# Exponentials of the chunk-wise key decays taken by ScalarE from the cumulated logs, with the block end as bias

## The chip, the cores and the metric

One core of one Trainium2 chip runs the whole program, two layers of a decoder step. The metric is the device time of one execution in microseconds. The kernel before takes 2090.56 us, the median of 3 runs (2089.39 to 2090.63).

## The reference, cut to what matters

Two of the three token mixers of each layer are gated linear attention: four GLA heads of 32 features and four HGRN2 heads of 64. Each is evaluated chunk by chunk from the cumulated logs `b` of the gates:

```python
b = jnp.cumsum(gc, axis=1)
decay = jnp.exp(jnp.where(causal, b[:, :, None] - b[:, None, :], -jnp.inf))
A = jnp.einsum('btshk,bshk->btsh', decay * qc[:, :, None], kc)
o = (jnp.einsum('btsh,bshv->bthv', A, vc)
     + jnp.einsum('bthk,bhkv->bthv', qc * jnp.exp(b), S))
b_last = b[:, -1]
S = (jnp.exp(b_last)[..., None] * S
     + jnp.einsum('bshk,bshv->bhkv', kc * jnp.exp(b_last[:, None] - b), vc))
```

There are 512 prompt positions and 8 samples of 8 positions (576 columns in the kernel). The exponent of a decay is never positive: the kernel, too, only takes exponentials of a later log less an earlier one.

## The kernel before, in words

**Layout.** Features lie on the 128 partitions, positions along the free dimension. `B`, `Q` and `K` hold the cumulated logs, the queries and the keys of three sets of 128 features, `ct` = 0 (the four GLA heads), 1 and 2 (two HGRN2 heads each). The prompt is cut into TT = 4 chunks of 128 positions, each chunk into NBLK = 8 blocks of BLK = 16.

**Across blocks.** For a query in block i of a chunk and a key in an earlier block, the decay is split at the end of block i-1: exp(b_query - b_end) goes to the query (item `qt`), exp(b_end - b_key) to the key (items `kt` 1 to 7, item i for the first 16 i positions of each chunk). TensorE multiplies the two (L1360). Other items serve the state (`eb`, `kd`), the samples (`sj`), and pairs inside a block (`h8`, `h4`, `pj`).

**One item through three engines.** Each set has NI = 17 items (`ITEMS`, in order `eb`, `kd`, `qt`, `kt` 1 to 7, then `sj`, `h8`, `h4`, `pj` 0 to 3). An item goes through one of three buffers of 576 columns, `Dr`, used in turn. GpSimd writes a difference of logs into it (`differences`, from L694), ScalarE turns it into an exponential in place (`exps`, L985), VectorE multiplies it with keys or queries into the operand that TensorE reads (`terms`, from L1909; `kt` at L1943) and signals `term_ready`. GpSimd waits for `term_ready` of the item three before, since that had the same buffer. `eb` needs no difference: ScalarE reads `B` itself (L967).

For `qt` GpSimd makes four differences (L716) and VectorE eight products: one with the queries (L1931) and seven that spread the result by head (L1935). `term_ready` comes with the last.

**Who does what in which order.** Every engine runs its own program in order; semaphores join them. `FIRST` is `eb` to `kt` 7, `REST` the other seven.

- GpSimd: `FIRST` of set 0; then for each set `REST` of the set, `FIRST` of the next set, and one product L754 for each head of the set (values spread over samples by a mask, 64 x 512, for the sample state). For set 0, `kt` item i is preceded by a memset of the unused part of the key tile (L706). L754 of head h waits until TensorE has used that of head h-2, and, for odd heads, until TensorE has used all five in-block products of the set.
- ScalarE: `eb`, `kd`, `qt`, `kt` 1 and 2 of the next set (`FIRST[:5]`), then the copy L1002 of the in-block rows (`E_rows`) out of PSUM, then `kt` 3 to 7 (`FIRST[5:]`).
- VectorE: `FIRST` of the next set in one go, then the masked in-block products of this set (L1985 for the samples, L1993 and L1998 for the prompt), the states (L2001, L2003), and so on.
- TensorE: L1394 sums the `pj` products; after L1002 it spreads the rows (L1403, L1406) and adds the level products (L1413), which L1993 reads; L1429 takes L754's result; L1446 to L1459 are the outputs. Between them stand idle products on constants (L1265).

`hand-off` is used below for the stretch in which set ct+1's `FIRST` is worked through while set ct's attention is finished; there are two in each layer, and an entry before them (set 0's items, with nothing of an earlier set beside them). The entry's TensorE work waits for the sample states, loaded by DMA at L686 and L687.

Of the kernel before, what the change touches and what calls it, by code (L numbers as in the profile page):

```python
# [23 lines left out]
ALU = mybir.AluOpType  # L24
ACT = mybir.ActivationFunctionType
AX = mybir.AxisListType

P = 128
D_MODEL, SEQ, DEPTH, NB, DEC, PAST = 1024, 512, 2, 8, 8, 1024
# [4 lines left out]
TT = SEQ // P  # L34
# [8 lines left out]
BLK = 16  # L43
# [42 lines left out]
NI = len(ITEMS)  # L86
# [2 lines left out]
SOON = 3  # L89
N_ROW = 1 + SUB  # L90
ITEM_AT = {x: n for n, x in enumerate(ITEMS)}


CAP = 160
# [25 lines left out]
CT = 3  # L120
# [90 lines left out]
def build(nc, d):  # L211

    ctx = ExitStack()
    with ctx:
# [92 lines left out]
        Kt = kt_.rearrange("p (i c s) -> p i c s", i=NBLK - 1, c=TT)  # L307
# [364 lines left out]
        def _(pool):  # L672
            pool.wait_ge(rest_in, 16)
            for L in range(DEPTH):
# [18 lines left out]
                def differences(ct, items, L=L):  # L693
                    Bp = B[:, ct, 0:SEQ].rearrange("p (c s) -> p c s", c=TT)  # L694
                    Bs = B[:, ct, SEQ:T].rearrange("p (b s) -> p b s", b=NB)
                    Bb = B[:, ct, 0:SEQ].rearrange("p (n s) -> p n s", s=SUB)
                    for kind, i in items:
                        it = L * CT * NI + ct * NI + ITEM_AT[(kind, i)]
                        if kind == "eb":
                            continue  # L700
                        D = Dr[:, it % 3, :]
                        if it >= 3:
                            pool.wait_ge(term_ready, it - 2)
                        if kind == "kt" and ct == 0:

                            nc.gpsimd.memset(Kt[:, i - 1, :, BLK * i:P], 0.0).then_inc(kt_zero, 1)  # L706
                        Dp = D[:, 0:SEQ].rearrange("p (c s) -> p c s", c=TT)
                        Ds = D[:, SEQ:T].rearrange("p (b s) -> p b s", b=NB)
                        if kind == "kd":
                            nc.gpsimd.tensor_tensor(Dp, Bp[:, :, P - 1:P].to_broadcast([P, TT, P]), Bp, ALU.subtract)  # L710
                            op = nc.gpsimd.tensor_tensor(Ds, Bs[:, :, DEC - 1:DEC].to_broadcast([P, NB, DEC]), Bs, ALU.subtract)
                        elif kind == "qt":
                            for c in range(TT):
                                b1 = Bp[:, c, BLK:P].rearrange("p (n s) -> p n s", s=BLK)
                                r1 = Bp[:, c, 0:P - BLK].rearrange("p (n s) -> p n s", s=BLK)[:, :, BLK - 1:BLK]
                                op = nc.gpsimd.tensor_tensor(  # L716
                                    Dp[:, c, BLK:P].rearrange("p (n s) -> p n s", s=BLK), b1,
                                    r1.to_broadcast([P, NBLK - 1, BLK]), ALU.subtract)
                        elif kind == "kt":
                            w = BLK * i  # L720
                            op = nc.gpsimd.tensor_tensor(Dp[:, :, 0:w], Bp[:, :, w - 1:w].to_broadcast([P, TT, w]),  # L721
                                                         Bp[:, :, 0:w], ALU.subtract)
                        elif kind in ("h8", "h4"):
                            m = 8 if kind == "h8" else 4
                            b2 = B[:, ct, 0:SEQ].rearrange("p (n s) -> p n s", s=2 * m)
                            op = nc.gpsimd.tensor_tensor(D[:, 0:SEQ].rearrange("p (n s) -> p n s", s=2 * m), b2,
                                                         b2[:, :, m - 1:m].to_broadcast([P, SEQ // (2 * m), 2 * m]), ALU.subtract)
                        elif kind == "pj":
                            w = SUB - i
                            op = nc.gpsimd.tensor_tensor(  # L730
                                D[:, 0:SEQ // SUB * w].rearrange("p (n s) -> p n s", s=w), Bb[:, :, i:SUB],
                                Bb[:, :, i:i + 1].to_broadcast([P, SEQ // SUB, w]), ALU.subtract)
                        else:
                            D4 = D[:, 0:SEQ].rearrange("p (b s t) -> p b s t", b=NB, s=DEC)
                            nc.gpsimd.tensor_tensor(D4, Bs.rearrange("p b (o t) -> p b o t", o=1).to_broadcast([P, NB, DEC, DEC]),
                                                    Bs.rearrange("p b (s o) -> p b s o", o=1).to_broadcast([P, NB, DEC, DEC]),
                                                    ALU.subtract).then_inc(raw_diff, 1)
                            pool.wait_ge(raw_diff, CT * L + ct + 1)
                            op = nc.gpsimd.tensor_scalar(D[:, 0:SEQ], D[:, 0:SEQ], 0.0, None, ALU.min)
                        op.then_inc(diff_ready, 1)  # L740
# [113 lines left out]
        def _(act):  # L854
# [30 lines left out]
            for L in range(DEPTH):  # L885
# [72 lines left out]
                def exps(ct, items, L=L):  # L958
                    for kind, i in items:
                        n = L * CT * NI + ct * NI + ITEM_AT[(kind, i)]  # L960
                        D = Dr[:, n % 3, :]
                        if kind == "eb":
                            act.wait_ge(dve_job, (L + 1) * DVE_N[-1])
                            act.wait_ge(pe_job, (L + 1) * NJ)
                            if n >= 3:
                                act.wait_ge(term_ready, n - 2)
                            nc.scalar.activation(D, B[:, ct, :], ACT.Exp).then_inc(exp_ready, 1)  # L967
                            continue
                        act.wait_ge(diff_ready, (L * CT + ct) * (NI - 1) + ITEM_AT[(kind, i)])
                        if kind == "kd":  # L970
                            v = D
                        elif kind == "qt":
                            v = D[:, 0:SEQ].rearrange("p (c s) -> p c s", c=TT)[:, :, BLK:P]
                        elif kind == "kt":
                            v = D[:, 0:SEQ].rearrange("p (c s) -> p c s", c=TT)[:, :, 0:BLK * i]
                        elif kind == "pj":
                            v = D[:, 0:SEQ // SUB * (SUB - i)]
                        elif kind in ("h8", "h4"):
                            m = 8 if kind == "h8" else 4
                            halves = D[:, 0:SEQ].rearrange("p (n b s) -> p n b s", b=2, s=m)  # L980
                            nc.scalar.activation(halves[:, :, 0, :], halves[:, :, 0, :], ACT.Exp, scale=-1.0)
                            v = halves[:, :, 1, :]
                        else:
                            v = D[:, 0:SEQ]
                        nc.scalar.activation(v, v, ACT.Exp).then_inc(exp_ready, 1)  # L985
# [1416 lines left out]
```

## Time and profile before

| | |
|---|---|
| median of 3 runs | 2090.56 us (2089.39 to 2090.63) |
| the profiled execution | 2088.28 us, span 2086.5 us |
| TensorE matmuls | 1953.4 us busy, 94% of the span, 15899 instructions |
| VectorE | 1019.8 us, 49% |
| ScalarE | 828.9 us, 40%, 1193 instructions |
| GpSimd | 274.1 us, 13%, 330 instructions |
| granted TensorE clock, mean | 0.967 of full speed |
| linear attention, layer 0 and 1 | from about 222 to 358 us and from about 1164 to 1303 us |

The time is that of an execution as the device reports it; the span runs from the first to the last instruction of the profile, and 1.8 us lie around it. Rows of a timeline or a chain begin with the start in us from the span's start and the duration in us. A row with `x2` or more merges instructions in a row: its duration is from the first one's start to the last one's end. What stands in brackets is the engine's idle time just before and what ended it. Consecutive instructions of one engine can overlap: the time from start to start is then shorter than a duration.

### The profile page before, as it was taken

Reading aid. Unit: us, or ns where it says so; the run is one execution under the profiler, and the core shown is the slowest. Engines: PE = TensorE matmul, PEld = TensorE weight load, DVE = VectorE, ACT = ScalarE, POOL = GpSimd, SP = SyncE. Lnnn points to the kernel's source line nnn. Section 1 sums busy time; section 2 is a strip of 40 time slices with the busy share of each in tenths; the row PEclk is TensorE's granted clock in tenths of the full one; section 3 lists DMA queues with packets and bytes.
Section 4 is the critical chain, followed back from the end, with each engine's and each line's share of the span. In section 5 each row is a group of like instructions: output and inputs, shape, how many; then the busy total and the mean of one; then the engine's idle time right before and its main releaser. Section 6 shows DMA issues by size and latency. Waiting matters only on the chain.

```text
span 2086.5 us, 37891 instructions
## 1 busy us (share of the span) xinstructions
PE 1953.4 (94%) x15899; PEld 1715.3 (82%) x15899; DVE 1019.8 (49%) x1329; ACT 828.9 (40%) x1193; POOL 274.1 (13%) x330
## 2 busy tenths in 40 slices
PE   7999888889999999999999788989979999999997
PEld 5899777669999999998899777669767777777775
DVE  4144565663433223323234565672336667667664
ACT  3344322452322112222344322461335666556564
POOL 3000543000100000003000443200310110011100
PEclk9999888999999999999999988999979999999999
DMA  4452201954663457321452300962347878778774
GB/s 184 155 199 81 87 1 43 415 232 144 238 241 104 149 211 255 107 73 51 161 201 81 112 2 3 405 282 95 143 161 252 292 262 280 282 267 289 278 265 118
DMA packets 78415, 375.57 MB, mean 180 GB/s; under 512 B 10160, under 2 KB 10576, under 8 KB 69424
## 3 DMA queue, kind: packets, MB, share of 16 engines
q1 hardware_dynamic: 70992, 354.47, 46.2%
q0 software_dynamic: 7296, 19.23, 3.2%
q8 instruction: 101, 1.65, 0.3%
q14 instruction: 26, 0.21, 0.0%
HBM read 357.21 MB, written 84.37 MB: 212 GB/s over the span
## 4 chain that ended last, share of the span: by engine, by line
PE 81%; DVE 8%; ACT 4%; POOL 3%; issue 3%; DMA 2%; SPq 0%; POOLq 0%; ACTq 0%; DVEq 0%
PE ps L1249 37%; PE ps L1723 16%; PE ps L1730 6%; PE ps L1295 5%; PE ps L1243 4%; PE ps L1265 3%; PE ps L1360 1%; DVE expert_weights_lo L2253 1%; ACT expert_weights_hi L1169 1%; POOL scratch L721 1%; PE ps L1394 1%; PE ps L1542 1%; DVE small L2060 1%; DVE scratch L2057 1%; POOL slot_table L804 1%
## 5 line engine op out<-in xcount | busy, mean ns | idle before, releaser
L2253 DVE TENSOR_TENSOR expert_weights_lo<-weight_ring,expert_weights_hi 128x1408 fp32r<-128x1408 f32 (+1 forms) x141 | 203.3, 1475 | 101.8 <-ACT expert_weights_hi L1169 101.3
L1169 ACT ACTIVATE expert_weights_hi<-weight_ring 128x1408 fp32r<-128x1408 f32 (+1 forms) x144 | 178.2, 1262 | 99.2 <-PE ps L1723 99.2
L1249 PE MATMUL ps<-ffn_in_hi,weights_hi 128*128 128x288 f32 x704 | 209.3, 297 | 4.5 <-DVE weights_lo L2130 3.3
L1249 PE MATMUL ps<-ffn_in_lo,weights_hi 128*128 128x288 f32 x704 | 208.4, 296 | 0.0
L1249 PE MATMUL ps<-ffn_in_hi,weights_lo 128*128 128x288 f32 x704 | 207.7, 295 | 0.0
L1249 PE MATMUL ps<-proj_in_hi,proj_weights_hi 128*128 128x288 f32 x608 | 183.8, 302 | 0.0
L1723 PE MATMUL ps<-expert_weights_hi,item_in_hi 128*128 128x352 f32 x512 | 172.4, 337 | 9.1 <-DVE expert_weights_lo L2253 5.5
L1249 PE MATMUL ps<-proj_in_lo,proj_weights_hi 128*128 128x288 f32 x608 | 179.3, 295 | 0.0
L1249 PE MATMUL ps<-proj_in_hi,proj_weights_lo 128*128 128x288 f32 x608 | 178.7, 294 | 0.0
L1723 PE MATMUL ps<-expert_weights_hi,item_in_lo 128*128 128x352 f32 x512 | 167.2, 327 | 0.0
L1723 PE MATMUL ps<-expert_weights_lo,item_in_hi 128*128 128x352 f32 x512 | 166.6, 325 | 0.0
L1265 PE MATMUL ps<-constants 128*128 128x128 f32 x980 | 135.7, 295 | 17.4 <-DMA normed_or_mixed<-s_hgrn 17.4
L1265 PEld LDWEIGHTS ps<-constants 128*128 128x128 f32 x980 | 126.1, 207 | 24.7 <-issue 20.3
L2253 DVE TENSOR_TENSOR expert_weights_lo<-residual,expert_weights_hi 128x1408 fp32r<-128x1408 f32 (+1 forms) x72 | 103.6, 1442 | 80.4 <-ACT expert_weights_hi L1169 80.4
L1249 PEld LDWEIGHTS ps<-ffn_in_hi,weights_hi 128*128 128x128 f32 x704 | 132.6, 188 | 5.2 <-DVE weights_lo L2130 3.8
L2130 DVE TENSOR_TENSOR weights_lo<-weight_ring,weights_hi 128x1024 fp32r<-128x1024 f32 (+1 forms) x60 | 79.8, 1332 | 114.3 <-ACT weights_hi L1119 114.3
L1249 PEld LDWEIGHTS ps<-ffn_in_hi,weights_lo 128*128 128x128 f32 x704 | 133.3, 189 | 0.0
L1249 PEld LDWEIGHTS ps<-ffn_in_lo,weights_hi 128*128 128x128 f32 x704 | 132.8, 189 | 0.0
L1169 ACT ACTIVATE expert_weights_hi<-residual 128x1408 fp32r<-128x1408 f32 (+1 forms) x72 | 88.8, 1234 | 103.5 <-PE ps L1723 103.5
L1723 PEld LDWEIGHTS ps<-expert_weights_hi,item_in_hi 128*128 128x128 f32 x512 | 97.7, 191 | 33.7 <-DVE expert_weights_lo L2253 20.0
L1842 DVE TENSOR_TENSOR proj_weights_lo<-weight_ring,proj_weights_hi 128x1024 fp32r<-128x1024 f32 x54 | 70.2, 1300 | 104.0 <-ACT proj_weights_hi L899 103.9
L1249 PEld LDWEIGHTS ps<-proj_in_hi,proj_weights_hi 128*128 128x128 f32 x608 | 114.0, 187 | 1.8 <-issue 0.8
(348 smaller groups left out, 4410.4 us busy)
## 6 DMA issues: line engine op xcount, KB each, us to landing
weight_ring<-w_gu_moe SPq DMA_DIRECT2D x89, 704.0 KB, 7.3
ok_s<-kcache SPq DMA_DIRECT2D x16, 2032.0 KB, 9.9
ov_s<-vcache SPq DMA_DIRECT2D x16, 2032.0 KB, 10.1
weight_ring<-w_dn_moe SPq DMA_DIRECT2D x55, 512.0 KB, 6.0
residual<-w_gu_moe SPq DMA_DIRECT2D x39, 704.0 KB, 6.9
weight_ring<-w_gu SPq DMA_DIRECT2D x44, 512.0 KB, 4.7
weight_ring<-w_feat SPq DMA_DIRECT2D x38, 512.0 KB, 3.6
residual<-w_dn_moe SPq DMA_DIRECT2D x33, 512.0 KB, 4.2
```

The costliest lines, as they stand in the source:

```text
L721: op = nc.gpsimd.tensor_tensor(Dp[:, :, 0:w], Bp[:, :, w - 1:w].to_broadcast([P, TT, w]), Bp[:, :, 0:w], ALU.subtract)
L804: nc.gpsimd.indirect_dma_start(tab, by_rows(slot_of[0:rows, n:n + 1]), pick_u[0:rows, r, tt, :], None).then_inc(tab_in, 16)
L1169: nc.scalar.activation(EWh[:, j % NW, 0:w], slot[:, 0:w], ACT.Copy).then_inc(ew_hi, 1)
L1243: op = nc.tensor.matmul(out_pair[:, a, :], w, rhs[:, a * HALF:a * HALF + HALF], start=k == 0, stop=k == kn - 1)
L1249: op = nc.tensor.matmul(out, x, y, start=k == 0 and n == 0, stop=k == kn - 1 and n == 2)
L1265: nc.tensor.matmul(ps[:, bank, col:col + P], const["ones"], const["ones"], start=True, stop=True, skip_group_check=True)
L1295: op = nc.tensor.matmul(ps[:, n % 8, :], h[x], w[y][:, kk, :], start=k == 0 and m == 0, stop=k == KC - 1 and m == 2)
L1723: op = nc.tensor.matmul(out, x[a], w[b][:, o:o + out.shape[-1]], start=first and n == 0, stop=last and n == 2)
L1730: op = nc.tensor.matmul(out[32 * m:32 * m + 32], x, w[:, m * c:m * c + c], start=first, stop=last)
L1842: v.tensor_tensor(Ul[:, u % 2, :], ring[:, (RING0[L] + u) % R, 0:1024], Uh[:, u % 2, :], ALU.subtract).then_inc(u_split, 1)
L2130: v.tensor_tensor(Wl[:, j % NSPLIT, 0:w], ring[:, n % R, 0:w], Wh[:, j % NSPLIT, 0:w], ALU.subtract).then_inc(w_split, 1)
L2253: v.tensor_tensor(EWl[:, j % NW, 0:w], slots[q][:, 0:w], EWh[:, j % NW, 0:w], ALU.subtract).then_inc(ew_split, 1)
```

## The change

The `kt` items leave GpSimd. ScalarE computes exp(b_end - b_key) in one step from `B`, as exp(-1 * b_key + bias) with b_end, a column of `B` on each partition, as the bias. A bias is one value for each partition, so the four chunks, whose ends differ, take one ACTIVATE each: 28 for a set instead of 7. ScalarE now waits itself for `term_ready` of the item that had the buffer before. GpSimd keeps only the memsets for set 0, without a wait, and `diff_ready` counts the items that still have a difference (`DIFFERENT`).

```diff
@@ -89,6 +89,7 @@
+DIFFERENT = [x for x in ITEMS if x[0] not in ("eb", "kt")]
@@ -699,11 +700,12 @@
                         if kind == "eb":
                             continue
                         D = Dr[:, it % 3, :]
+                        if kind == "kt":
+                            if ct == 0:
+                                nc.gpsimd.memset(Kt[:, i - 1, :, BLK * i:P], 0.0).then_inc(kt_zero, 1)
+                            continue
                         if it >= 3:
                             pool.wait_ge(term_ready, it - 2)
-                        if kind == "kt" and ct == 0:
-
-                            nc.gpsimd.memset(Kt[:, i - 1, :, BLK * i:P], 0.0).then_inc(kt_zero, 1)
@@ -716,10 +718,6 @@
-                        elif kind == "kt":
-                            w = BLK * i
-                            op = nc.gpsimd.tensor_tensor(Dp[:, :, 0:w], Bp[:, :, w - 1:w].to_broadcast([P, TT, w]),
-                                                         Bp[:, :, 0:w], ALU.subtract)
@@ -966,13 +964,19 @@
-                        act.wait_ge(diff_ready, (L * CT + ct) * (NI - 1) + ITEM_AT[(kind, i)])
+                        if kind == "kt":
+                            w = BLK * i
+                            act.wait_ge(term_ready, n - 2)
+                            for c in range(TT):
+                                end = B[:, ct, c * P + w - 1:c * P + w]
+                                op = nc.scalar.activation(D[:, c * P:c * P + w], B[:, ct, c * P:c * P + w], ACT.Exp, bias=end, scale=-1.0)
+                            op.then_inc(exp_ready, 1)
+                            continue
+                        act.wait_ge(diff_ready, (L * CT + ct) * len(DIFFERENT) + DIFFERENT.index((kind, i)) + 1)
-                        elif kind == "kt":
-                            v = D[:, 0:SEQ].rearrange("p (c s) -> p c s", c=TT)[:, :, 0:BLK * i]
```

## Rows read from the trace of the kernel before

**Rows 1.** The page, its chain that ended last, by line.

```profile
PE ps L1249 37%; PE ps L1723 16%; PE ps L1730 6%; PE ps L1295 5%; PE ps L1243 4%; PE ps L1265 3%; PE ps L1360 1%; DVE expert_weights_lo L2253 1%; ACT expert_weights_hi L1169 1%; POOL scratch L721 1%; PE ps L1394 1%; PE ps L1542 1%; DVE small L2060 1%; DVE scratch L2057 1%; POOL slot_table L804 1%
```

**Rows 2.** The chain in order of time, layer 0's entry (start, duration, what).

```profile
237.33 1.32 POOL scratch L735
...
238.74 1.75 POOL scratch L739
```

**Rows 3.** TensorE's timeline: layer 0's entry, block products of both layers.

```profile
248.13 1.16 PE L1394 MATMUL ps<-scratch,constants 128*128 128x128 f32 x8 [1.53 <-DVE scratch L1973]
...
257.94 5.20 PE L1413 MATMUL ps<-weight_ring 32*128 32x64 f32 x96
...
1200.19 0.34 PE L1403 MATMUL ps<-scratch,constants 32*64 32x64 f32 x8 [1.63 <-ACT scratch L1002]
...
1201.43 2.78 PE L1413 MATMUL ps<-weight_ring 32*128 32x64 f32 x96
```

**Rows 4.** The chain in order of time, layer 1's entry.

```profile
1165.14 9.43 DMA normed_or_mixed<-s_hgrn
...
1192.25 0.95 PE ps L1394 x8
```

**Rows 5.** The chain in order of time, layer 0's second hand-off.

```profile
302.59 0.64 DVE scratch L1931
...
304.35 0.41 DVE scratch L1935 x2
...
304.83 2.33 POOL scratch L721 x4
...
307.75 1.19 POOL scratch L721
...
310.64 0.27 DVE scratch L1985
```

**Rows 6.** GpSimd's timeline, layer 0's hand-offs.

```profile
269.14 2.04 POOL L754 TENSOR_TENSOR scratch<-values,constants 64x512 f32<-64x512 f32 x2 [4.83 <-PE ps L1429]
...
299.47 2.48 POOL L716 TENSOR_TENSOR scratch<-linear 128x112 f32<-128x112 f32 x4 [1.12 <-DVE scratch L1973]
...
308.89 2.73 POOL L754 TENSOR_TENSOR scratch<-values,constants 64x512 f32<-64x512 f32 x2
311.58 1.03 POOL L735 TENSOR_TENSOR scratch<-linear 128x512 f32<-128x512 f32 x1
312.71 1.49 POOL L739 TENSOR_SCALAR scratch<-scratch 128x512 f32<-128x512 f32 x1
```

**Rows 7.** ScalarE's timeline, layer 0's hand-offs; L1010 and L1018 read PSUM.

```profile
280.07 0.22 ACT L1010 ACTIVATE scratch<-ps 128x64 f32<-128x64 f32 x1
...
282.66 0.30 ACT L1018 ACTIVATE scratch<-ps,small 128x64 f32<-128x64 f32 x1
...
285.02 0.61 ACT L1023 ACTIVATE scratch<-scratch 128x512 f32<-128x512 f32 x1
285.54 0.24 ACT L1024 ACTIVATE scratch<-scratch 128x64 f32<-128x64 f32 x1
285.69 1.34 ACT L985 ACTIVATE scratch<-scratch 128x512 f32<-128x512 f32 x3
...
301.98 0.92 ACT L985 ACTIVATE scratch<-scratch 128x448 f32<-128x448 f32 x3 [2.92 <-POOL scratch L716]
302.81 0.63 ACT L1002 ACTIVATE scratch<-ps 128x576 f32<-128x576 f32 x1
```

**Rows 8.** VectorE's timeline: first block product read, layer 0 and 1; last `kt` product.

```profile
263.66 0.67 DVE L1993 TENSOR_TENSOR scratch<-ps,constants 128x512 f32<-128x512 f32 x1
...
309.57 1.15 DVE L1943 TENSOR_TENSOR scratch<-linear,scratch 128x448 f32<-128x448 f32 x1 [0.23 <-ACT scratch L985]
...
1207.68 0.67 DVE L1993 TENSOR_TENSOR scratch<-ps,constants 128x512 f32<-128x512 f32 x1
```

**Rows 9.** Stretches of 4 us: length, busy time by engine, PEclk (clock), DMA.

```profile
258.00:262.00 4.00, 4.00 (x84) 4.00 (x77) 2.67 (x4) 2.13 (x5) 4.00 (x6) 0.50 0.00 0
```

## The prediction

> **What bounds the kernel now.** I read the page's chain by line first [rows 1]: it is TensorE for four fifths, and the line this change removes, the GpSimd difference at L721, is in it with 1% of the span, some 18 us over two layers. A share of the chain is not a saving, so I went to the chain in order of time, in the two linear-attention stages alone. Each has an entry (set 0) and two hand-offs (set 0 to 1, set 1 to 2), six places where L721 could matter.
>
> *Entry, layer 0.* The chain goes through the `kt` differences, then through the `sj` difference L735 and its minimum L739 on GpSimd [rows 2], and TensorE waits 1.53 us for the product it leads to [rows 3]. *Entry, layer 1.* The state load holds TensorE until 1174.56, and from there the chain is TensorE's own queue up to its first `pj` product at 1192.25 [rows 4]: what ScalarE, GpSimd and VectorE do beside it is covered.
>
> *Hand-offs.* All four repeat one pattern [rows 5]: GpSimd's four `qt` differences end, ScalarE takes their exponential, VectorE makes the masked queries (L1931, seven L1935) until 304.76, and only then is a buffer of the three-deep ring free. Five differences follow one another from 304.83, the last one's exponential and product (L1943) come behind it, and L1985 starts at 310.64. From the end of the `qt` difference (299.47 + 2.48 = 301.95) [rows 6] that is 8.7 us. The other three show the same lines.
>
> **The change part by part.** The page's execution takes 2088.28 us for a span of 2086.5 us, and the median of the runs shown is 2090.56. I add the sum of differences to the median.
>
> *Removed:* L721 on GpSimd, seven differences for each of six sets. The five on the path at a hand-off take from 304.83 to 308.94, 4.1 us [rows 5], and the last exponential lies between them and the last product at 309.57 [rows 8], 0.6. *Added:* for each, four ACTIVATEs instead of one, 28 for 7, each with the block end as a pointer for the bias. Price of one: 64 columns without a pointer hold ScalarE from 285.54 to 285.69, 0.15 us, and 512 hold it from 285.02 to 285.54 [rows 7]; that is 0.10 us fixed and 0.83 ns a column. A pointer adds 0.08: 64 columns from PSUM last 0.22 without (L1010) and 0.30 with one (L1018) [rows 7]. So 0.18 to 0.19 fixed; I take 0.185. Items 3 to 7 have 48, 64, 80, 96 and 112 columns in a chunk: 0.90, 0.95, 1.01, 1.06, 1.11, in all 5.03 us (20 x 0.185 + 1600 x 0.00083). That is as long as the removed row of differences with its last exponential (4.7). So the direct gain is nil; what remains is that VectorE's last product no longer runs against a GpSimd difference.
>
> *Moved:* this is where the time goes. GpSimd passes the `kt` items without waiting, so what is queued behind them comes sooner. At a hand-off these are two products L754 (the values spread over samples), whose waits are satisfied by then. Before they ran beside the end: 308.89 to 311.62, 2.73 us for two against 2.04 alone [rows 6], while VectorE's 448-column product lasted 1.15 [rows 8] against 0.64 for L1931 of the same size [rows 5]. Both are slower, and 2.04 + 0.6 is 2.64 of the 2.73: their times add up, nothing overlaps. In the changed kernel the pair starts at the end of the `qt` difference, 0.64 us before VectorE's L1931 and L1935, which all read two SBUF operands, and the end of those sets the start of item 3's exponential. With T the end of the `qt` difference: L754 to T+1.02, L1931 to T+1.65, L754 to T+2.67, L1935 x7 (303.23 to 304.76, 1.5) to T+4.2, five items of exponentials to T+9.4 (fill of 0.1 and waits with them), the last product 0.6: T+10.0 against T+8.7. Each hand-off **+1.3**.
>
> The trace shows slowing on both sides but not how the two share. If they shared in proportion (1.15 over 0.64, a factor of 1.8), 2.7 us of company would cost VectorE 0.9 and not 1.4. The Trainium skill (SBUF — State Buffer, section on the two separate sides) says the pair of ports that VectorE and GpSimd share is an exclusive lock for the whole instruction, the later one fully blocked; by it the cost would be about 1.4, and the trace agrees in that the times add.
>
> At the second hand-offs the `sj` difference and minimum come next in GpSimd's queue (at the first ones GpSimd stops at the third L754, waiting for TensorE). They wait for item 5's product: exponential T+7.2, product T+7.7. Then L735 1.03 [rows 6] to T+8.75, with item 6's product (0.5) held until then. L739 takes 1.49 alone [rows 6] and 1.75 beside VectorE's last product [rows 2], so it too excludes. It ends at T+10.3 to T+10.75, and the last product, ready to go at T+9.4, ends at T+10.9 to T+11.35: **+2.4**, with bounds of +1.4 (the minimum disturbs nothing) and +2.7.
>
> *Entry, layer 0:* item 3's exponential starts at 232.66, item 5's ends at 235.6, its product at 236.1, and L735 starts there and not at 237.33 [rows 2]: **-1.2**. TensorE's own queue, 1.53 us behind [rows 3], caps it at -1.5; at the low end -0.8. *Entry, layer 1:* 0, hidden by TensorE's queue [rows 4]. The seven memsets on GpSimd that were between differences now run in one row, under 2 us, before anybody needs them.
>
> *One more step:* the copy of the in-block rows, L1002, is queued on ScalarE behind items 1 and 2. Their eight ACTIVATEs take 8 x 0.185 + 0.16 = 1.64 us where two took 0.35 (0.83 from the `qt` start to L1002, less 0.48) [rows 7]: L1002 and TensorE's block products are 1.3 us later. In layer 0's first hand-off they end at 263.14 (257.94 + 5.20) [rows 3]; with -1.2 and +1.3 still at 263.2, and VectorE, which took them from 263.66 [rows 8], comes to them at 263.8. In layer 1 they end at 1204.21 and are taken from 1207.68. Covered, but by VectorE's own lateness: where L754 costs nothing, this becomes the limit in layer 0, at -0.4 and no better.
>
> Sum: -1.2 + 1.3 + 2.4 + 0 + 1.3 + 2.4 = **+6.2 us**, 2096.8. Later stages follow the end of the linear stage and shift with it: the sample caches are loaded only after the last mix and state.
>
> **The rivals.**
> (a) *L754 holds VectorE, the minimum does not*: the second hand-offs cost +1.4, in all +4.2, 2094.8. For it: no row has L739 beside a two-operand product at its full length. Against: 1.75 against 1.49.
> (b) *No holding at the queries*, since L1935 reads broadcast operands and nothing shows that form beside L754. Then a hand-off is T + 0.64 + 0.6 + 1.5 + 5.2 + 0.6 = T+8.6, -0.1 each, and layer 0's first stops at -0.4 net with its entry, as above: -0.7, 2089.9. Against: L1943 is held by this very L754 [rows 6, 8].
> (c) *Faster*: the pointer costs nothing behind another ACTIVATE (0.10 fixed), so items 3 to 7 take 3.3 us, each hand-off gains 1.7 more, and L754 holds nobody. Layer 0's start comes to -1.3 by TensorE's products, the others to -1.8 each: -6.7, 2083.9. It decides at the spacing of ACTIVATEs: under 0.15 us fixed the sign could turn.
> (d) *Slower by the clock*: TensorE idles 1.63 us ahead of L1403 in layer 1 [rows 3] and would idle 2.9. The clock was at half in 258 to 262 [rows 9], after a pause of the same kind, and there 96 products took 5.20 us against 2.78 [rows 3]. That lateness is covered (1204.21 + 1.3 + 3.0 is 1208.5, VectorE comes to them at 1207.68 + 1.3 = 1209.0). What isn't: the value products afterwards, behind a longer wait, would run at half clock more often. The 96 products bound that at 2.4 us a group; I take a third, 0.8, in each of three hand-offs: +8.6, 2099.2.
> (e) *Slower because ACTIVATEs don't overlap when four are chained*: 0.245 fixed (0.30 less 64 columns), 1.2 more in each hand-off: +11, 2101.6. Against: L1010, L1018 and L1024 all let the next start 0.1 us before their end.
>
> **How the numbers follow.** Forecast 0.50, (a) 0.15, (b) 0.18, (c) 0.06, (d) 0.08, (e) 0.03. The time is the forecast's, 2096.8; its own range is 2095 to 2099 (bounds of the entry, -0.8 to -1.5, and of the second hand-offs). The 80% range runs from (b) to just short of (e): 2089.0 to 2101.0. About 0.2% (4.2 us) is what can be told from no change here. Slower takes the forecast, (d), (e) and more than half of (a), 0.70; the same takes (b) and the rest of (a), 0.24; faster (c), 0.06.
>
> **What would show it.** In ScalarE's timeline items 3 to 7 as five groups of four, 5.0 us from first to last, with 0.23 us from start to start at 48 columns. In GpSimd's timeline two L754 straight behind the `qt` difference. In VectorE's, the seven L1935 ending about 1.4 us later after T, and the last L1943 of set 2 over 1 us long, of set 1 at 0.6. From T to L1985: 10.0 and 11.1 in place of 8.7. TensorE's wait ahead of L1394 at layer 0's entry down to about 0.3 us. The prediction is wrong if T to L1985 stays at or under 8.7; then the first things to look at are the spacing of the ACTIVATEs and whether L1935 kept its 1.5 us.

## The result, and the profile after

The changed kernel takes 2091.78 us (median of 20 runs, 2088.93 to 2097.34), the kernel before beside it 2089.34 us (20 runs, 2083.11 to 2093.99). The ratio is 1.0018, 95% interval 1.0010 to 1.0026: slower by some 3.8 us (0.18%), where +6.2 was forecast. One kernel's runs spread over about 10 us, with the mean granted clock of TensorE (0.963 in the changed kernel's quickest run, 0.958 in its slowest); so a difference is read from the ratio of many runs, and what makes it from the times inside one execution. The profiled execution of the changed kernel took 2096.36 us for a span of 2094.6, 8.1 us more than that of before and near the top of its own runs.

The page, part 1 (busy us, share, instructions) and the head of the chain by line:

```profile
PE 1966.6 (94%) x15899; PEld 1728.6 (83%) x15899; DVE 1015.7 (48%) x1329; ACT 853.2 (41%) x1319; POOL 243.0 (12%) x288
...
PE ps L1253 36%; PE ps L1727 16%; PE ps L1734 6%; PE ps L1299 5%; PE ps L1247 4%; PE ps L1269 3%; PE ps L1364 1%; PE ps L1417 1%; DVE expert_weights_lo L2257 1%; ACT expert_weights_hi L1173 1%; PE ps L1398 1%; PE ps L1546 1%; PE ps L1539 1%; POOL slot_table L802 1%; DVE small L2064 1%
```

Against [rows 1], GpSimd's L721 has left the chain, as it had to. New in it is L1417, the block products on TensorE (L1413 before): a line that was covered at every hand-off. (Other lines moved by 2 to 4: the values over samples L754 are L752, the `sj` difference and minimum L735 and L739 are L733 and L737, the copy L1002 is L1006, the queries L1931 and L1935 are L1935 and L1939, the `kt` products L1943 are L1947, L1985 and L1993 are L1989 and L1997; in TensorE's queue L1394, L1403, L1413, L1422, L1429 and L1446 are L1398, L1407, L1417, L1426, L1433 and L1450, and its idle products L1265 are L1269; ScalarE's exponentials L985 are L989, VectorE's second block reading L1998 is L2002. The new ACTIVATEs are L972.)

The chain in order of time, layer 0's second hand-off (start, duration, what), which answers [rows 5]:

```profile
299.80 0.68 POOL scratch L718 x2
...
300.50 0.58 ACT scratch L989
301.08 1.64 ACT scratch L972 x8
302.72 0.54 ACT scratch L1006
...
303.30 0.48 PE ps L1407 x4
303.78 2.01 PE ps L1410 x4
305.79 4.96 PE ps L1417 x48
310.75 1.05 PE ps L1426 x16
311.80 2.86 PE ps L1269 x12
314.66 1.90 PE ps L1433 x4
```

This is another chain. In [rows 5] it went from the `qt` exponential to VectorE's queries, the five GpSimd differences and VectorE's last product. Now it goes from the `qt` exponential through the eight ACTIVATEs of items 1 and 2 and the copy L1006 that is queued behind them, and stays in TensorE's queue from there. TensorE's timeline (start, duration, instructions; in brackets the idle time before, and its releaser), two hand-offs of layer 0 and one of layer 1:

```profile
254.93 0.43 PE L1407 MATMUL ps<-scratch,constants 32*64 32x64 f32 x8 [2.80 <-ACT scratch L1006]
...
303.30 0.48 PE L1407 MATMUL ps<-scratch,constants 64*64 64x64 f32 x4 [2.50 <-ACT scratch L1006]
...
305.58 5.17 PE L1417 MATMUL ps<-weight_ring 64*128 64x64 f32 x48
...
1206.22 0.34 PE L1407 MATMUL ps<-scratch,constants 32*64 32x64 f32 x8 [2.92 <-ACT scratch L1006]
...
1207.54 5.20 PE L1417 MATMUL ps<-weight_ring 32*128 32x64 f32 x96
```

and the stretches of 4 us after the second and the third of these pauses (length, busy time by engine, PEclk, DMA):

```profile
302.00:306.00 4.00, 2.70 (x14) 1.55 (x14) 2.90 (x10) 3.02 (x13) 0.84 (x1) 0.61 0.01 4
306.00:310.00 4.00, 4.00 (x42) 4.00 (x40) 2.47 (x4) 3.38 (x13) 2.10 (x2) 0.50 0.00 0
310.00:314.00 4.00, 4.00 (x34) 3.82 (x33) 3.43 (x8) 0.00 (x0) 2.67 (x3) 0.50 0.00 0
314.00:318.00 4.00, 4.00 (x22) 2.17 (x22) 1.37 (x5) 0.00 (x0) 0.00 (x0) 0.50 0.00 0
...
1208.00:1212.00 4.00, 4.00 (x84) 4.00 (x80) 1.83 (x4) 4.00 (x17) 0.00 (x0) 0.50 0.00 0
```

The pause ahead of L1407 has grown from 1.63 [rows 3] to 2.92 us, and the granted clock behind it is 0.50, that is 1.2 of 2.4 GHz. The 96 products take 5.20 us where 2.78 was the rule [rows 3], and the 48 of the second hand-offs take as long; so it goes in all four hand-offs (in the kernel before in one of four).

VectorE's timeline of the same hand-off shows what the prediction had looked at:

```profile
301.11 0.83 DVE L1935 TENSOR_TENSOR scratch<-linear,scratch 128x448 f32<-128x448 f32 x1 [1.54 <-ACT scratch L989]
301.98 1.82 DVE L1939 TENSOR_TENSOR weight_ring<-scratch,constants 128x128 f32<-128x128 f32 x5
...
309.41 0.80 DVE L1947 TENSOR_TENSOR scratch<-linear,scratch 128x448 f32<-128x448 f32 x1 [0.15 <-ACT scratch L972]
310.13 0.27 DVE L1989 TENSOR_TENSOR scratch<-ps,constants 64x128 f32<-64x128 f32 x1
310.85 0.69 DVE L1997 TENSOR_TENSOR scratch<-ps,constants 128x512 f32<-128x512 f32 x1 [0.45 <-PE ps L1417]
...
313.32 0.98 DVE L2002 TENSOR_TENSOR scratch<-scratch,ps 64x448 f32<-64x448 f32 x2
```

with GpSimd and ScalarE beside it:

```profile
300.42 2.42 POOL L752 TENSOR_TENSOR scratch<-values,constants 64x512 f32<-64x512 f32 x2
307.81 1.04 POOL L733 TENSOR_TENSOR scratch<-linear 128x512 f32<-128x512 f32 x1 [4.97 <-DVE scratch L1947]
308.93 1.67 POOL L737 TENSOR_SCALAR scratch<-scratch 128x512 f32<-128x512 f32 x1
```

```profile
300.98 1.73 ACT L972 ACTIVATE scratch<-linear 128x16 f32<-128x16 f32 x8
302.62 0.63 ACT L1006 ACTIVATE scratch<-ps 128x576 f32<-128x576 f32 x1
304.23 5.14 ACT L972 ACTIVATE scratch<-linear 128x48 f32<-128x48 f32 x20 [0.98 <-DVE scratch L1939]
```

VectorE's first block read, L1997, waits 0.45 us for TensorE's L1417. In [rows 8] the wait was the other way round: the products lay ready. VectorE's last result for the value products (L2002) is there at 314.30, at T+13.8 by the T of the table below. TensorE begins them at 316.49, when its own queue lets it: it is late by itself.

The hand-offs side by side, in us after T, the end of GpSimd's `qt` difference. "Products" is the end of the block products, "L1989" the start of VectorE's first reading after the `kt` products, "values" the start of TensorE's value products (L1450), with which the hand-off ends. Four numbers are the four hand-offs (layer 0 first, second; layer 1 first, second):

| kernel | pause | copy starts | products | L1989 | values |
|---|---|---|---|---|---|
| before | 1.5, 1.2, 1.6, 1.0 | 0.86 | 8.5, 5.5, 5.6, 5.5 | 8.70 | 17.2, 12.4, 17.2, 12.4 |
| changed | 2.8, 2.5, 2.9, 2.5 | 2.16 | 10.2, 10.3, 9.4, 10.1 | 9.50, 9.66, 9.50, 9.67 | 18.6, 16.0, 17.9, 14.7 |
| fill_pause | 0.9, 0.5, 0.9, 0.5 | 2.16 | 6.8 to 6.9 | 9.50, 9.68, 9.50, 9.68 | 18.0, 13.4, 18.0, 13.4 |
| copy_first | 1.2, 0.9, 1.3, 0.9 | 0.51 | 5.2 (all) | 9.49, 9.68, 9.50, 9.67 | 18.0, 13.4, 18.0, 13.4 |
| values_late | 2.9, 2.4, 2.9, 2.5 | 2.16 | 10.3, 9.9, 10.1, 10.3 | 8.56 | 18.6, 14.7, 18.4, 16.0 |
| both | 1.2, 0.8, 1.3, 0.7 | 0.51 | 5.2 (all) | 8.56 | 17.0, 12.7, 17.1, 12.7 |
| before_copy_late | 2.8, 2.2, 2.9, 2.5 | 2.15 | 10.3, 9.4, 8.5, 8.5 | 8.70 | 18.6, 14.7, 17.1, 12.4 |

**Where the profiled 8.1 us are.** The hand-offs, T to the value products, +1.3, +3.65, +0.65 and +2.35, make 7.95. Layer 0's entry gave back 1.5 (from the end of set 0's `qt` difference to that of set 1: 24.28 us, 25.81 before). Another 2.1 us came between the value products of layer 0's second hand-off and the end of set 2's `pj` products. The clock was full again from 320 to 332 us and at half once more from 334 to 340, and there L1364 and the first L1398 took 7.95 us in place of 5.75 in the chain. The rest, -0.45, is spread over the other stages. This execution is not a typical one: change_again below, the same kernel, took 3.5 us over the span of before in its profiled execution, with hand-offs of +1.4, +2.3, +0.8 and +2.3.

### The profile page after: what moved, and what is told of

Read it like the earlier page. It is cut to its first block, busy times and chain, and to the rows that moved or that the text cites. A ratio compares the mean times of both kernels' runs of the same rounds, so it can differ in the third digit from the quotient of the medians.

```text
span 2094.6 us, 37975 instructions
## 1 busy us (share of the span) xinstructions
PE 1966.6 (94%) x15899; PEld 1728.6 (83%) x15899; DVE 1015.7 (48%) x1329; ACT 853.2 (41%) x1319; POOL 243.0 (12%) x288
## 4 chain that ended last, share of the span: by engine, by line
PE 83%; DVE 6%; ACT 4%; issue 2%; POOL 2%; DMA 2%; SPq 0%; POOLq 0%; ACTq 0%; DVEq 0%
PE ps L1253 36%; PE ps L1727 16%; PE ps L1734 6%; PE ps L1299 5%; PE ps L1247 4%; PE ps L1269 3%; PE ps L1364 1%; PE ps L1417 1%; DVE expert_weights_lo L2257 1%; ACT expert_weights_hi L1173 1%; PE ps L1398 1%; PE ps L1546 1%; PE ps L1539 1%; POOL slot_table L802 1%; DVE small L2064 1%
## 5 line engine op out<-in xcount | busy, mean ns | idle before, releaser
L1269 PE MATMUL ps<-constants 128*128 128x128 f32 x980 | 139.2, 300 | 17.5 <-DMA normed_or_mixed<-s_hgrn 17.5
L1269 PEld LDWEIGHTS ps<-constants 128*128 128x128 f32 x980 | 129.3, 212 | 24.9 <-issue 20.4
```

The costliest lines, as they stand in the source:

```text
L1269: nc.tensor.matmul(ps[:, bank, col:col + P], const["ones"], const["ones"], start=True, stop=True, skip_group_check=True)
```

## The experiments

Each was timed in 12 runs beside 35 of the kernel before on the same chip. The first four kernels of the table shared a chip, the next four a second one and the last four a third; the medians of the kernel before were 2089.76, 2087.30 and 2088.73 us. The ratio, with its 95% interval, is the recorded one. It is not the quotient of the medians, and the quotient of the plain means differs from it by up to 0.0008 (fill_pause 0.9990, both 1.0004): a difference under 0.001 is no verdict.

| kernel | median | ratio to before |
|---|---|---|
| change_again | 2093.06 | 1.0022 (1.0013 to 1.0032) |
| fill_pause | 2086.98 | 0.9998 (0.9984 to 1.0011) |
| copy_first | 2089.18 | 1.0000 (0.9986 to 1.0015) |
| values_late | 2092.94 | 1.0019 (1.0010 to 1.0028) |
| both | 2087.78 | 0.9999 (0.9988 to 1.0009) |
| before_copy_late | 2092.93 | 1.0023 (1.0006 to 1.0041) |
| entry_only | 2085.52 | 0.9991 (0.9977 to 1.0004) |
| before_fill | 2088.41 | 0.9997 (0.9984 to 1.0010) |
| copy_first_again | 2089.41 | 1.0010 (0.9995 to 1.0025) |
| both_again | 2087.43 | 1.0002 (0.9989 to 1.0015) |
| both_fill | 2088.45 | 1.0006 (0.9994 to 1.0018) |
| entry_again | 2085.27 | 0.9985 (0.9972 to 0.9998) |

**The theories.** By theory A the clock is the cause: the copy is late, TensorE pauses 2.5 to 2.9 us, its clock falls, and the block products at half clock end after VectorE's queue. By theory B, the prediction's, it is the GpSimd products L752, brought forward, that hold VectorE's queries. The expectations call A the clock and B the port.

*change_again.* The changed kernel as it is.

> The changed kernel once more, as the base of the runs beside it. Two theories of its loss. Clock: the copy of the in-block rows stands behind eight ACTIVATEs instead of two, TensorE pauses 2.5 to 2.8 us ahead of L1407 instead of 1.0 to 1.6, its clock goes to half, and the block products end at about T+10.3 (T is the end of GpSimd's qt difference), later than VectorE wants them. Port: the two products L752 come forward beside VectorE's masked queries and hold them 0.9 us. Both expect here: time 3 to 5 us over the kernel before; block products (L1417) 5.2 us each in at least three of four hand-offs; T to L1989 9.5 to 9.7 us; masked queries done at T+3.7.

1.0022: the loss is there again, 4.7 us by the means. Its pauses (2.92, 2.35, 2.92 and 2.49 us) were followed by the half clock at every hand-off too, at the third for a part of the products (5.18, 5.18, 3.67 and 5.17 us).

*fill_pause.* More idle products of TensorE (L1269, results unused) ahead of the copy's pause, in the changed kernel:

```diff
-                        idle_products(3, 3)
+                        idle_products(12 if j == SUB - 1 and ct + 1 < CT else 3, 3)
```

> The changed kernel with nine more idle products (2.1 us at full clock) on TensorE behind the last in-block product of sets 0 and 1, in the pause ahead of L1407. Nothing else moves. Clock: L1417 back to 2.8 us in at least three of four hand-offs, first value product of set 1 at T+13.4 instead of T+14.8 to T+16.0, time 2 to 4 us under change_again, near the kernel before. Port: T to L1989 stays 9.5 to 9.7 and the time stays within 1 us of change_again.

0.9998, 0.24% under change_again. The copy is as late as before, at T+2.16, and the values' GpSimd products still hold VectorE (L1989 at T+9.50 and 9.68). Only the long pause is gone, and with it the half clock of the products. TensorE's timeline, layer 0's second hand-off:

```profile
300.56 2.92 PE L1269 MATMUL ps<-constants 128*128 128x128 f32 x24
303.97 0.33 PE L1407 MATMUL ps<-scratch,constants 64*64 64x64 f32 x4 [0.49 <-ACT scratch L1006]
304.24 1.13 PE L1410 MATMUL ps<-scratch,constants 64*128 64x512 f32 x4
305.20 2.77 PE L1417 MATMUL ps<-weight_ring 64*128 64x64 f32 x48
307.89 0.69 PE L1426 MATMUL ps<-values,scratch 128*64 128x64 f32 x16
308.51 1.60 PE L1269 MATMUL ps<-constants 128*128 128x128 f32 x12
310.04 1.08 PE L1433 MATMUL ps<-scratch 64*64 64x512 f32 x4
314.50 1.76 PE L1450 MATMUL ps<-scratch,values 128*64 128x128 f32 x14 [3.38 <-DVE scratch L2002]
```

Nine more idle products (18 of the 24 instructions of the first row) bring the 48 block products from 5.17 to 2.77 us, and the value products wait for VectorE again. Idle work may lift the clock elsewhere too: the mean granted clock of these 12 runs is 0.970, of the kernel before beside them 0.964. The next experiment has no idle work.

*copy_first.* ScalarE's queue takes the copy ahead of items 1 and 2 instead of behind them:

```diff
-EARLY = 5
+EARLY = 3
```

> The changed kernel with the copy of the in-block rows ahead of kt items 1 and 2 in ScalarE's queue (EARLY = 3 instead of 5). Clock: the pause ahead of L1407 falls from 2.5 to 2.8 us to about 1.1, L1417 takes 2.8 us in at least three of four hand-offs, time 2 to 4 us under change_again. Port: masked queries still end at T+3.7 and L1989 at T+9.5 to T+9.7, time within 1 us of change_again.

1.0000, level with fill_pause and reached without any idle work. ScalarE's timeline has 0.63 us of copy between the `qt` exponential and the eight ACTIVATEs:

```profile
301.42 0.63 ACT L1006 ACTIVATE scratch<-ps 128x576 f32<-128x576 f32 x1
301.95 1.74 ACT L972 ACTIVATE scratch<-linear 128x16 f32<-128x16 f32 x8
```

Its mean granted clock is 0.967. The two together settle it: what costs is not that the copy is late but that TensorE idles so long for it. In one the copy is as late as in the change, in the other there is no idle work, and both are level with the kernel before.

*values_late.* GpSimd waits with the values over samples until the set's last `kt` product, as before the change; the copy stays behind the ACTIVATEs:

```diff
                         if h == 0 and ct + 1 < CT:
+                            pool.wait_ge(term_ready, L * CT * NI + (ct + 1) * NI + ITEM_AT[("kt", NBLK - 1)] + 1)
```

> The changed kernel where GpSimd waits for the last kt product of the next set before the first L752, so that the two products lie behind VectorE's masked queries, about where they were before. Port: masked queries done at T+2.8, T to L1989 8.6 to 8.9, time 3 to 4 us under change_again. Clock: block products still at half clock and ending at about T+10.3, so that they become the limit of set 1 and the time falls by 1 us or less.

1.0019, no gain over the change (1.0022 beside it), although the trace shows VectorE 1.1 us earlier (L1989 at T+8.56). The value products begin where TensorE's queue at half clock lets them (T+18.6, 14.7, 18.4 and 16.0). Theory B's cost is real in the trace, and hidden behind theory A's.

*both.* The copy first and the values late (both diffs; lines from L752 on stand 2 further down in this kernel and in values_late).

> The changed kernel with both mends: the copy ahead of kt items 1 and 2, and L752 behind the last kt product of the next set. If clock and port are both real and add up once the first is mended, L1989 comes at T+8.6, the block products are done by T+5.2 at full clock, the values start at T+17.1 (set 0) and T+12.3 (set 1), and the time is 3.5 us under copy_first, which is 3 us under the kernel before, ratio about 0.9985. If the port costs nothing even then, it stays within 1 us of copy_first.

0.9999. VectorE's queries are at their old length, and the last `kt` product at its shortest, 0.62 us (it is 0.80 above, beside L737). VectorE's and TensorE's timelines of the second hand-off, and a stretch:

```profile
300.98 0.62 DVE L1937 TENSOR_TENSOR scratch<-linear,scratch 128x448 f32<-128x448 f32 x1 [1.54 <-ACT scratch L991]
301.64 1.10 DVE L1941 TENSOR_TENSOR weight_ring<-scratch,constants 128x128 f32<-128x128 f32 x5
...
308.36 0.62 DVE L1949 TENSOR_TENSOR scratch<-linear,scratch 128x448 f32<-128x448 f32 x1 [0.56 <-ACT scratch L974]
```

```profile
310.15 2.96 PE L1435 MATMUL ps<-scratch 64*64 64x512 f32 x4 [2.47 <-POOL scratch L754]
```

```profile
310.00:314.00 4.00, 3.85 (x14) 1.43 (x16) 3.50 (x9) 0.00 (x0) 3.91 (x5) 0.57 0.00 0
```

L1989 comes at T+8.56, 1.1 us before copy_first's, but the values begin only 0.65 earlier, at T+12.70. What is late next is the product L1433 (L1435 in this kernel), which needs the held-back values. So the cure of the one pause has opened another: TensorE idles 2.47 us for those values, and L1435 behind it takes 2.96 us, mostly at half clock (0.57 in the stretch). In both_again below the clock was still 0.99 there (from 309 to 312 us), L1435 took 2.07 us after a pause of 2.48, and the values began at T+12.26. The expected gain over copy_first was not to be seen in these runs, so both were run again side by side.

*copy_first_again, both_again.*

> The changed kernel with the copy of the in-block rows ahead of the kt items of its set, once more, so that the next kernel stands beside it on the same chip. If the clock after TensorE's pause was the whole measurable loss, it is level with the kernel before (1.000, within 0.001), and some 4 us under what the changed kernel took.

> Copy first and the values over samples held back on GpSimd until the last kt product. In its trace each hand-off ran from the end of the qt difference to the first value product in 17.04 and 12.70 us where copy_first took 18.02 and 13.36. If those 1.0 and 0.65 us reach the end, this is 3.3 us under copy_first_again (ratio to it 0.9984). If the end goes by what TensorE's clock does elsewhere, or other work takes the gain back, the two are level within 1.5 us, as the earlier runs on two different chips seemed to say.

1.0010 and 1.0002, which is 1.7 us apart with an uncertainty of about 4: between the two expectations, and no verdict. Over both pairs the mean ratios are 1.0005 and 1.0000. In copy_first_again one pause of 1.29 us, and in both_again two of 1.28 and 1.29, were followed by products of 5.18 us; they ended by T+8.6 and cost nothing there.

*both_fill.* `both` with seven idle products in place of three ahead of the pause:

> The same, with seven idle products in place of three ahead of TensorE's pause before the copy product, at both hand-offs. By the theory that short pauses of 0.7 to 1.3 us at the hand-offs cost no clock it is level with both_again (within 1 us). If they too cost some of the clock in the set that follows, it is 1 to 3 us under it, and would then be the quickest version: some 2 to 4 us under the kernel before.

1.0006, the pauses 0.4 us at the first hand-offs and none at the second, and every group of products at 2.77. No gain is seen: in both_again the products at half clock were covered, and what they cost is too small for these runs.

*before_copy_late.* The counterproof in the kernel before: seven short ACTIVATEs on ScalarE ahead of the copy, results unused, nothing else changed. GpSimd and VectorE keep their order.

```diff
+                    if ct + 1 < CT:
+                        for z in range(7):
+                            nc.scalar.activation(SM[:, 33 + z:34 + z], const["ones"][:, 0:1], ACT.Exp, bias=eps_col)
```

> The kernel before with one thing added: seven one-column ACTIVATEs (about 1.3 us) ahead of the copy of the in-block rows of sets 0 and 1, whose results nobody reads. The kt differences stay on GpSimd, L754 stays where it was. Clock: the pause ahead of L1403 becomes 2.3 to 2.9 us, L1413 takes 5.2 us in at least three of four hand-offs, time 3 to 5 us over the kernel before, by which the changed kernel's whole loss is had without the change. Port: nothing of it is touched, so T to L1985 stays at 8.7 and the time within 1 us of the kernel before.

1.0023, with a wide interval (1.0006 to 1.0041; its runs went from 2081.02 to 2098.80 us): a loss of the change's size without any part of it but the late copy. The profiled execution is one of its quickest (2083.97 us), and in it two of four groups of products took 5.2 us and two 3.6, where 5.2 was expected in at least three; the hand-offs are +1.4, +2.3, -0.15 and 0. So its trace shows the mechanism and its runs the size. Its chain at layer 0's second hand-off, and the stretch after the pause:

```profile
304.18 1.30 ACT small L1003 x7
305.48 0.54 ACT scratch L1005
...
306.07 0.33 PE ps L1406 x4
...
307.64 4.96 PE ps L1416 x48
```

```profile
308.00:312.00 4.00, 4.00 (x42) 4.00 (x40) 3.27 (x5) 1.57 (x3) 4.00 (x5) 0.50 0.00 0
```

*before_fill.* The kernel before, with seven idle products for three.

> The kernel before with four more idle products (0.95 us at full clock) on TensorE in its own pause of 1.0 to 1.6 us ahead of L1403. It tells how much the kernel before loses to the same cause. Clock: in the profile one of four hand-offs had L1413 at half clock; filled, none has, and the time is 1 to 2 us under the kernel before. If half clock there costs nothing, it is within 0.5 us.

0.9997 (0.9984 to 1.0010): the kernel before loses nothing measurable to its own pauses of 1.0 to 1.6 us, though one of them was followed by the half clock [rows 3, 9]. The interval doesn't rule out the 1 to 2 us of the expectation.

*entry_only, entry_again.* ScalarE takes the `kt` exponents in the first set of a layer only; in the other two GpSimd's differences stay:

```diff
-DIFFERENT = [x for x in ITEMS if x[0] not in ("eb", "kt")]
+ON_GP = [[x for x in ITEMS if x[0] != "eb" and (x[0] != "kt" or ct)] for ct in range(3)]
...
-                        if kind == "kt":
-                            if ct == 0:
+                        if kind == "kt" and ct == 0:
...
+                        elif kind == "kt":
+                            w = BLK * i
+                            op = nc.gpsimd.tensor_tensor(Dp[:, :, 0:w], Bp[:, :, w - 1:w].to_broadcast([P, TT, w]),
+                                                         Bp[:, :, 0:w], ALU.subtract)
```

> The change for set 0 alone (both layers), sets 1 and 2 as before. What it gains at the entry of layer 0 (TensorE's wait of 1.5 us gone) is left, what it costs at the hand-offs is not there: time 1.5 us under the kernel before, T to L1985 8.7, L1413 as in the kernel before. If the loss came from the entry's work, by memsets or clock, it would be over the kernel before.

> ScalarE takes the kt exponents only in the first set of each layer; in the other two the GpSimd differences stay, and with them the order of the hand-offs. The entry of layer 0 was 1.2 to 1.5 us shorter this way in the trace of the changed kernel. Theory: 1.2 to 1.5 us under the kernel before, ratio 0.9993 to 0.9994. Rival: the gain is given back because set 0's copy and products then come at other moments for TensorE's clock, ratio 1.000.

0.9991 and 0.9985, mean 0.9988, 2.5 us under the kernel before with an uncertainty of some 2. It is the lowest of all; that it is faster than before is likely and not certain. Its hand-offs are those of before (values at T+17.2 and T+12.4); in entry_only's profiled execution one of the four was 1.0 longer (T+13.4), with a pause of 1.19 us and products of 5.18. The size is compatible with the gain at the entry, 1.5 and 1.4 us in their two traces; whether there is more is open.

## Why the prediction was right and wrong

**The sum.** +6.2 forecast, +3.8 measured (interval +2.1 to +5.4), and the direction is right. The hand-offs by the forecast were +1.3, +2.4, +1.3, +2.4; to the value products the trace has +1.3, +3.65, +0.65, +2.35. That looks like a hit and is luck. At the point that the forecast named, T to L1985 (now L1989), the trace has +0.8, +0.96, +0.8 and +0.97. With the clock kept up, in fill_pause and copy_first, the value products are late by no more than that, +0.8, +1.0, +0.8 and +1.0, together 3.6; the other 4.4 of the 7.95 come by the mechanism of rival (d), which had been given 0.08. Those 3.6 less 1.5 at the entry would be +2.1 by the traces; the runs of these kernels gave 0.9998 to 1.0010, so what is left of the change without the clock is 0 to +2 us, not told from nothing by intervals of 3 us to either side. The forecast had its sum from that part.

**Price of an ACTIVATE: right.** 5.03 us for items 3 to 7, measured 5.14 to the end of the last; 1.64 for the eight of items 1 and 2, measured 1.64 in the chain. So the direct gain was nil, as said (L1989 at T+8.56 in `both`, where nothing holds VectorE, for 8.70 before), and rivals (c) and (e) fall. The Trainium skill (ScalarE: Activation LUTs, section What ACT_TABLE_LOAD costs) gives 186 ns and 0.833 ns a column without a pointer, 93 more for one, and 93 of overlap between neighbours: net the 0.185 that the rows of before had given, and the trace agrees.

**Copy 1.3 us later: right** (T+0.86 to T+2.16), and the covering claim behind it is **the step that failed**. The prediction weighed the products' end for the first hand-offs only, where it counts little (layer 0's values at T+18.6 with the half clock, T+18.0 without). At the second hand-offs, where they end at T+5.5 before, it took it for safe; there 48 products at half clock run to T+10.3, and VectorE is ready for them at T+9.94 (0.45 us of waiting in the trace). And it priced the half clock by these products alone: behind them come L1426 (1.12 at half clock, 0.69 in fill_pause), twelve instructions of idle products (2.93, 1.60) and L1433 (1.97, 1.08), another 2.65 us of lateness before the values. The right sum for rival (d) was in the trace of before: 5.20 for 2.78, and the same factor on all that is queued until the wait ends.

**L752 holds VectorE's queries: right in kind, 0.94 and not 1.4.** The kt product of item 1 starts at T+3.65 for T+2.72. One instruction at a time (GpSimd's second L752 and VectorE's first L1939; the last row is that same VectorE product alone, in `both`):

```profile
301.42 1.42 POOL L752 TENSOR_TENSOR scratch<-values,constants 64x512 f32<-64x512 f32 x1
```

```profile
301.98 1.01 DVE L1939 TENSOR_TENSOR weight_ring<-scratch,constants 128x128 f32<-128x128 f32 x1
```

```profile
301.64 0.29 DVE L1941 TENSOR_TENSOR weight_ring<-scratch,constants 128x128 f32<-128x128 f32 x1
```

L1935 is over at 301.94, and L752 ends 0.90 us after that, its 1.03 alone less 0.14. L752 is over at 302.84, and L1939 ends 0.15 after that, its 0.29 less 0.14. L1935 itself ends 0.48 after the first L752 (301.46), its 0.62 less 0.14. So the one that comes later is held until the other is through, and only some 0.14 us of it run beside the other's end. The Trainium skill (SBUF — State Buffer, section SBUF: two separate sides), which the prediction cites, calls this an exclusive lock for the whole instruction, and this trace agrees but for those 0.14 us. What was mis-sized is the change of hands: the forecast counted three of them at nothing, and three times 0.14 is the 0.4 between 1.4 and 0.94. The 0.9 of the shared slowing, which it put aside, has the right size by the wrong mechanism. The pair L752 takes 2.42 for 2.04 by the same rule.

**The minimum holds the last `kt` product: wrong.** +2.4 was forecast at the second hand-offs for VectorE, of which 1.1 for L733 and L737. L1947 of 448 columns took 0.80 beside the minimum L737 and 0.62 alone (in `both`). The 384-column one took 0.96 beside the difference L733 for 0.56, held as by L752; this second lateness is covered, since VectorE then waits for ScalarE's next exponential anyway, and L1989 came at T+9.66 for T+9.50 in the first hand-offs: 0.17 us in all. Rival (a) had this right. The GpSimd minimum, which reads one tensor, hardly stops VectorE (0.17 us) and is itself stretched from 1.49 to 1.67.

**Entry of layer 0: right**, -1.2 with a cap of -1.5, measured -1.5. (In the other profiled executions with this entry it is -0.4 to -1.5; change_again has the -0.4.) TensorE's timeline has no wait left to speak of ahead of the first L1398 (1.53 in [rows 3]):

```profile
243.58 1.90 PE L1381 MATMUL ps<-scratch,constants 128*128 128x64 f32 x16
245.60 1.16 PE L1398 MATMUL ps<-scratch,constants 128*128 128x128 f32 x8
```

**Later stages follow unchanged: wrong by some 2 us** in the profiled execution, which had the half clock again from 334 us (L1364, L1398). That this too comes from the late copy is not shown: `both` and entry_only, whose copy is not late, had 0.50 between 332 and 336 us, where the kernel before, fill_pause and copy_first had 1.00.

## What to carry to other kernels

When an instruction is split into several on one engine, follow what is queued behind it to the engine that waits for it: here eight short ACTIVATEs put a copy back by 1.3 us, TensorE's pause grew from 1.2 to 2.5 us, and what it did for the next 10 us took up to twice as long. Price such a pause not by its length alone but by the doubled time of what stands in TensorE's queue behind it; the cure is to move the small copy ahead in its queue or to give TensorE idle products for that time, and then to look whether another pause has opened, as in `both`. Where two engines exclude each other, go through their instructions one by one: the sum of the merged rows hides who waited for whom. A forecast that hits the size can do so by the wrong mechanism: fill_pause, copy_first, values_late and before_copy_late told the clock from the contention of the engines, and each is an edit of one to three lines.

## What the runs showed of the hardware

- All sixteen pauses of TensorE between 2.16 and 2.92 us ahead of the copy's product (changed kernel, change_again, values_late, before_copy_late; one profiled execution each) were followed by block products of 3.6 to 5.2 us in place of 2.8. Of the nineteen from 1.06 to 1.63 us twelve left them at 2.8 and seven did not: 1.51 us in the kernel before, 1.29 in copy_first_again, 1.28 and 1.29 in both_again, 1.19, 1.51 and 1.62 in entry_only. None of 0.95 us or less was followed by slow products. So length alone doesn't decide; what else does is open.
- The clock doesn't come back at once when work does: in layer 0's second hand-off TensorE was busy in every slice from 306 to 318 us and had 0.50 throughout; from 320 it had 1.00. Nor does it need a long pause to fall: from 320 to 332 us TensorE was idle for 0.23 us in all, and from 334 to 340 it had 0.50.
- A GpSimd product of two tensors and a VectorE product of two tensors exclude each other, but for some 0.14 us at each change of hands. In the five profiled executions with L752 beside the queries the later one ended its own length less 0.12 to 0.14 us after the earlier one, in all 60 cases.
- A GpSimd minimum that reads one tensor doesn't exclude VectorE's product of two tensors: 0.80 us for 0.62, and 1.67 for 1.49.
